# A decoder layer on one core: its first stage in four parts of two k tiles, with conversions inside it

**Trace summary.** One profiled execution on the slowest core, in us unless ns is written; L12 is line 12 of the kernel. 1 busy time (PEld: TensorE's weight loads), 2 busy tenths in 40 slices (PEclk: granted clock), 3 DMA queues, 4 the chain that ended last, 5 costly groups with the idle time before them and its releaser, 6 DMA issues. The chain is left out here.

```text
span 1867.3 us, 28890 instructions
## 1 busy us (share of the span) xinstructions
PE 1714.5 (92%) x8860; PEld 1329.4 (71%) x8861; DVE 1134.7 (61%) x1809; ACT 621.7 (33%) x784; POOL 592.1 (32%) x705
## 2 busy tenths in 40 slices
PE   5999999999999999999698999538999999999875
PEld 2777787777888899999577878426767677677532
DVE  4667666666767676667366877844456433346358
ACT  2333323333333322222131111014556443456334
POOL 0122221122222221122025466633344333334247
PEclk8899999999999999999899999759999999999988
DMA  7443344334333323332285444159999957579986
GB/s 257 163 137 107 115 148 136 124 132 137 102 97 90 91 63 92 99 102 70 70 251 184 135 133 134 63 165 321 341 338 378 375 197 242 170 273 361 354 336 237
DMA packets 171080, 341.68 MB, mean 183 GB/s; under 512 B 18836, under 2 KB 109748, under 8 KB 165983
## 3 DMA queue, kind: packets, MB, share of 16 engines
q1 hardware_dynamic: 148518, 285.35, 45.8%
q0 software_dynamic: 17648, 54.82, 7.9%
q10 hardware_dynamic: 4818, 0.26, 0.2%
HBM read 275.81 MB, written 64.58 MB: 182 GB/s over the span
## 5 line engine op out<-in xcount | busy, mean ns | idle before, releaser
L1532 DVE TENSOR_TENSOR w_gu_lo<-w_gu_raw,w_gu_hi (+1 forms) x64 | 146.5, 2292 | 144.6 <-ACT w_gu_hi L1525 134.2
L860 DVE TENSOR_TENSOR w_lo<-w_raw,w_hi 128x1024 fp32r<-128x1024 f32 x112 | 138.6, 1241 | 132.3 <-ACT w_hi L539 129.6
L651 POOL TENSOR_TENSOR o_r<-o_ms,neg_half 128x4 f32<-128x4 f32 (+1 forms) x16 | 16.8, 1052 | 634.6 <-DVEq L914 634.6
L685 PE MATMUL pr<-ua_hi,w_hi 128*128 128x512 f32 x448 | 185.0, 413 | 9.9 <-DVE ua_lo L865 9.9
L1961 PE MATMUL py<-w_dn_w,hhT 128*128 x400 | 183.7, 603 | 8.3 <-ACT hhT L1785 4.4
L685 PE MATMUL pr<-ub_hi,w_hi 128*128 128x288 f32 (+1 forms) x672 | 189.2, 336 | 0.0
L685 PE MATMUL pr<-ub_lo,w_hi 128*128 128x288 f32 (+1 forms) x672 | 183.8, 327 | 0.0
L685 PE MATMUL pr<-ub_hi,w_lo 128*128 128x288 f32 (+1 forms) x672 | 183.6, 327 | 0.0
L1929 PE MATMUL ph<-w_gu_hi,x_hi 128*128 (+1 forms) x400 | 180.1, 450 | 2.5 <-DVE x_lo L1825 2.5
L685 PE MATMUL pr<-ua_lo,w_hi 128*128 128x512 f32 x448 | 179.1, 400 | 0.0
L685 PE MATMUL pr<-ua_hi,w_lo 128*128 128x512 f32 x448 | 179.1, 400 | 0.0
(11 more groups left out here) (334 smaller groups left out, 3388.5 us busy)
## 6 DMA issues: line engine op xcount, KB each, us to landing
w_raw<-in_w_in SPq DMA_DIRECT2D x112, 512.0 KB, 4.1
w_gu_raw<-in_w_e_gate SPq DMA_DIRECT2D x32, 1024.0 KB
w_gu_raw<-in_w_e_up SPq DMA_DIRECT2D x32, 1024.0 KB
w_dn_w<-in_w_e_down SPq DMA_DIRECT2D x32, 1024.0 KB
w_mod<-in_w_mod_rest SPq DMA_DIRECT2D x16, 1024.0 KB
y_t<-y_scratch SPq DMA_DIRECT2D x16, 1024.0 KB, 8.6
w_ring<-in_w_mod_first SPq DMA_DIRECT2D x4, 2048.0 KB, 16.5
x_cols<-in_x_prompt_t SPq DMA_DIRECT2D x32, 256.0 KB, 4.8
```

The lines of the kernel that those rows point to most:

```text
L651: pool.tensor_tensor(o_r[:, 0:c], o_ms[:, 0:c], keep["neg_half"][:, 0:c], ALU.pow).then_inc(o_rs, 1)
L685: last = pe.matmul(pr[n % 2][:, a * 512:a * 512 + c], w[:, n % WS, k, :], x[:, k, a * c:(a + 1) * c], start=(k == 0 and m == 0), stop=(k = ...
L860: dve.tensor_tensor(w_lo[:, n % WS], w_raw[:, n % WRAW], w_hi[:, n % WS].bitcast(F32), ALU.subtract).then_inc(lo_done, 1)
L1532: dve.tensor_tensor(w_slot(keep["gu_lo"], s, lo, hi), w_slot(keep["gu_raw"], r, lo, hi), w_slot(keep["gu_hi"], s, lo, hi).bitcast(F32), AL ...
```

**Starting point.**

| what | value |
|---|---|
| median of 3 runs | 1866.45 us (1858.99 to 1866.88) |
| profiled execution: its own time, its span | 1868.97 us, 1867.3 us |
| busy share of TensorE, VectorE, ScalarE, GpSimd | 92%, 61%, 33%, 32% |
| idle time of TensorE ahead of the projection's matmuls on ua_hi (L685, 448 of them), nearly all ended by ua_lo of VectorE | 9.9 us |
| VectorE, the short vectors in the first block (L270 to L282) | 32.44 to 34.79 us |
| gather of one part (8 weight loads and matmuls of 9 columns, L216) | 1.06 us |
| conversion of one k tile: u_f, ua_hi (ScalarE), ua_lo (VectorE) | 0.80, 0.63, 0.69 us |
| low half of one weight tile (VectorE, L860) | 1.23 us |

**Computes.**

```python
mod = jax.nn.silu(c) @ w_mod + b_mod
shift1, scale1, gate1, shift2, scale2, gate2 = jnp.split(mod[:, None, :], 6, axis=-1)
u = x * (1.0 + scale1) + shift1
p = u @ w_in
cb, cc, cv, q, f, i, g = jnp.split(p, cuts, axis=-1)
y_conv, new_buf = _short_conv_mixer(cb, cc, cv, conv_buf, conv_w)
y_rec, new_s = _hgrn2_mixer(q, f, i, g, s0, lb, gnorm_w)
mix = jnp.concatenate([y_conv, y_rec], axis=-1) @ w_out
x = _layer_norm(ALPHA * x + gate1 * mix, ln_g[0], ln_b[0])
```

**Patch.** The columns of w_mod are laid out anew, so that each of the four parts holds shift and scale of two k tiles. After each part its two k tiles are modulated. Six of the eight k tiles of the first segment have a buffer of their own (`x_first`), are loaded between the parts of w_mod, and are converted inside the first block; so is the first weight tile in both halves, and the high half of the second. The converted tiles and their semaphores live across both blocks. The gather of a part comes directly behind its product. The eight small loads of short vectors become one load of a packed array, and the operations on them move to an earlier place in VectorE's program. The last two k tiles and the third weight tile are loaded in the first block too.

```diff
                 for c in range(NT_CH):
                     sp.dma_start(w_ring[:, c % WR].rearrange("p k n -> p (k n)"), io["w_mod_first"][c]).then_inc(w_in[c % WR], 16)
-                for k in range(XR):
-                    sp.dma_start(keep["x_cols"][:, k], io["x_prompt_t"][k * P:(k + 1) * P, 0:SP_TOK]).then_inc(keep["x_in"][k], 16)
-                for j in range(2):
-                    sp.dma_start(keep["w_raw"][:, j].rearrange("p k n -> p (k n)"), io["w_in"][0, j]).then_inc(keep["raw_in"][j], 16)
+                    if c < NT_CH - 1:
+                        load_first(2 * c)
+                        load_first(2 * c + 1)
+                for j in range(WRAW):
+                    sp.dma_start(w_raw[:, j].rearrange("p k n -> p (k n)"), io["w_in"][0, j]).then_inc(raw_in[j], 16)
+                    if j == 0:
+                        for k in range(XFIRST, KT):
+                            sp.dma_start(keep["x_cols"][:, k % XR], io["x_prompt_t"][k * P:(k + 1) * P, 0:SP_TOK]).then_inc(keep["x_in"][k % XR], 16)
...
+                def convert_first(k):
+                    act.wait_ge(x_first_in[k], 16)
+                    if k % 2 == 0:
+                        act.wait_ge(mod_rdy, k // 2 + 1)
+                    if k >= 2:
+                        act.wait_ge(u_rdy, k - 1)
+                    act.activation(u_f[:, k % 2, :], x_first[:, k, :], ACT.Identity, bias=modT[:, k, 0:1], scale=modT[:, KT + k, 0:1])
+                    act.drain()
+                    act.activation(ua_hi[:, k, :], u_f[:, k % 2, :], ACT.Copy).then_inc(u_act, 1)
+
+                for k in range(XFIRST):
+                    convert_first(k)
+                for j in range(2):
+                    act.wait_ge(raw_in[j], 16)
+                    act.activation(w_hi[:, j], w_raw[:, j], ACT.Copy).then_inc(hi_done, 1)
...
                 for c in range(NT_CH):
                     chunk(c)
-                    if c:
-                        gather(c - 1)
-                gather(NT_CH - 1)
+                    gather(c)
...
                 for c in range(NT_CH):
                     collect(c)
-                dve.wait_ge(cT_ps, 2 + NT_CH)
...
+                    if c == NT_CH - 1:
+                        dve.wait_ge(hi_done, 1)
+                        dve.tensor_tensor(w_lo[:, 0], w_raw[:, 0], w_hi[:, 0].bitcast(F32), ALU.subtract).then_inc(lo_done, 1)
+                    modulation_of(c)
+                    if c < NT_CH - 1:
+                        low_first(2 * c)
+                        low_first(2 * c + 1)
...
-                split_hi(0)
-                split_hi(1)
-                for q in range(KT):
+                for q in range(XFIRST, KT):
                     convert(q)
...
-                split_lo(0)
-                for q in range(KT):
+                for q in range(XFIRST, KT):
                     low_u(q)
-                    if q == 3:
-                        split_lo(1)
+                split_lo(1)
...
-    a["w_mod_first"] = w_mod[:, :, 0:2 * D].reshape(KT, P, -1, 512).transpose(2, 1, 0, 3).reshape(-1, P, KT * 512)
+    a["w_mod_first"] = w_mod[:, :, 0:2 * D].reshape(KT, P, 2, -1, 256).transpose(3, 1, 0, 2, 4).reshape(-1, P, KT * 512)
```

More of the change, by code:

```diff
@@ L15 @@
+import math
 from contextlib import ExitStack
@@ L71 @@
 WRAW = 3
+XFIRST = KT - 2
 OUTS = [((1, SEQ, D), "float32"), ((DEC_B, DEC_L, D), "float32"), ((1, 1, 2, CONV_DIM), "float32"),
@@ L112, in modulation_phase @@
         lbt = sb("lbt", [P, 8, HEADS])
+        x_first = sb("x_first", [P, XFIRST, SP_TOK])
+        u_f, w_hi, w_lo, w_raw, ua_hi, ua_lo = (keep[n] for n in ("u_f", "w_hi", "w_lo", "w_raw", "ua_hi", "ua_lo"))
+        hi_done, lo_done, u_act, u_rdy, raw_in = (keep[n] for n in ("hi_done", "lo_done", "u_act", "u_rdy", "raw_in"))
         blk_idx = sb("blk_idx", [P, CH // 2], I32)
@@ L126, in modulation_phase @@
         modT_ps, idx_rdy = sem("modT_ps"), sem("idx_rdy")
+        mod_rdy, lb_rdy = sem("mod_rdy"), sem("lb_rdy")
+        x_first_in = [sem("x_first_in%d" % k) for k in range(XFIRST)]
         evac0 = sem("b_quad_clear")
@@ L134, in _, with load_first @@
                 sp.dma_start(c_rows[1:NROW, :], io["c_sample"]).then_inc(c_in, 16)
+                def load_first(k):
+                    sp.dma_start(x_first[:, k], io["x_prompt_t"][k * P:(k + 1) * P, 0:SP_TOK]).then_inc(x_first_in[k], 16)
                 for c in range(NT_CH):
                     sp.dma_start(w_ring[:, c % WR].rearrange("p k n -> p (k n)"), io["w_mod_first"][c]).then_inc(w_in[c % WR], 16)
-                for k in range(XR):
-                    sp.dma_start(keep["x_cols"][:, k], io["x_prompt_t"][k * P:(k + 1) * P, 0:SP_TOK]).then_inc(keep["x_in"][k], 16)
-                for j in range(2):
-                    sp.dma_start(keep["w_raw"][:, j].rearrange("p k n -> p (k n)"), io["w_in"][0, j]).then_inc(keep["raw_in"][j], 16)
+                    if c < NT_CH - 1:
[6 more added lines that the diff above has]
+                            sp.dma_start(keep["x_cols"][:, k % XR], io["x_prompt_t"][k * P:(k + 1) * P, 0:SP_TOK]).then_inc(keep["x_in"][k % XR], 16)
             @block.scalar
@@ L144, in _ @@
                 act.dma_start(conv_rows[:, :], io["state_conv"][0].rearrange("b r c -> (b r) c")).then_inc(conv_in, 16)
+                act.dma_start(head_par[:, :, :].rearrange("p h c -> p (h c)"), io["head_rows"]).then_inc(small_in, 16)
                 act.wait_ge(c_in, 32)
@@ L147, in _ @@
                 act.wait_ge(evac0, 1)
[L148 to L155, removed]
+                for v in range(2):
+                    act.dma_start(b_quad[0:NROW, :].rearrange("p (c v n) -> p c v n", c=NT_CH, v=2)[:, :, v, :],
+                                  row_bcast(io["b_mod"][0, v * D:(v + 1) * D], NROW).rearrange("p (c n) -> p c n", c=NT_CH)).then_inc(b_in, 16)
+                act.wait_ge(lb_rdy, 1)
                 act.activation(lbt[:, 2, :], lbt[:, 1, :], ACT.Sigmoid)
                 act.activation(lbt[:, 3, :], lbt[:, 1, :], ACT.Sigmoid, scale=-1.0).then_inc(c_sigd, 1)
+                def convert_first(k):
[12 more added lines that the diff above has]
+                    act.activation(w_hi[:, j], w_raw[:, j], ACT.Copy).then_inc(hi_done, 1)
             @block.gpsimd
@@ L238, in _ @@
                 dve.tensor_copy(keep["conv_state_s"][:, :, :], ps_x[:, 0:HEADS * 16].rearrange("p (h r) -> p h r", h=HEADS)).then_inc(cT_rdy, 1)
+                dve.wait_ge(small_in, 16)
+                dve.tensor_tensor(lbt[:, 1, :], head_par[:, :, 0], head_par[:, :, 0], ALU.subtract).then_inc(lb_rdy, 1)
+                dve.wait_ge(c_sigd, 2)
+                dve.reciprocal(lbt[:, 4, :], lbt[:, 3, :])
+                dve.drain()
+                dve.tensor_tensor(lbt[:, 5, :], lbt[:, 2, :], lbt[:, 4, :], ALU.mult)
+                dve.drain()
+                dve.reciprocal(lbt[:, 6, :], lbt[:, 5, :])
+                dve.drain()
+                dve.tensor_tensor(lbt[:, 7, :], lbt[:, 5, :], lbt[:, 6, :], ALU.mult)
+                dve.drain()
+                dve.tensor_tensor(head_par[:, :, 0], lbt[:, 7, :], lbt[:, 7, :], ALU.subtract)
+                dve.drain()
+                dve.tensor_scalar(head_par[:, :, 1], head_par[:, :, 0], -1.0, 1.0, ALU.mult, ALU.add)
                 dve.wait_ge(idx_rdy, 1)
@@ L254, in _ @@
                 dve.memset(keep["conv_carry"][:, :, :], 0.0)
-                dve.wait_ge(b_in, 16)
+                dve.wait_ge(b_in, 32)
                 def collect(c):
@@ L261, in collect, with modulation_of @@
                     dve.tensor_tensor(mod_q[:, c % 2, :], ps_m[c % 2][:, :], b_quad[:, c * 512:(c + 1) * 512], ALU.add).then_inc(quad, 1)
+                def modulation_of(c):
+                    dve.wait_ge(cT_ps, 3 + c)
+                    at = 4 * c * NROW
+                    dve.tensor_copy(modT[:, 2 * c:2 * c + 2, :], ps_t[:, at:at + 2 * NROW].rearrange("p (k r) -> p k r", k=2))
+                    dve.tensor_scalar(modT[:, KT + 2 * c:KT + 2 * c + 2, :], ps_t[:, at + 2 * NROW:at + 4 * NROW].rearrange("p (k r) -> p k r", k=2),
+                                      1.0, None, ALU.add).then_inc(mod_rdy, 1)
@@ L263, in _, with low_first @@
+                def low_first(k):
+                    dve.wait_ge(u_act, k + 1)
+                    dve.tensor_tensor(ua_lo[:, k, :], u_f[:, k % 2, :], ua_hi[:, k, :].bitcast(F32), ALU.subtract).then_inc(u_rdy, 1)
                 for c in range(NT_CH):
                     collect(c)
-                dve.wait_ge(cT_ps, 2 + NT_CH)
-                dve.tensor_copy(modT[:, 0:KT, :], ps_t[:, 0:KT * NROW].rearrange("p (k r) -> p k r", k=KT))
-                dve.tensor_scalar(modT[:, KT:2 * KT, :], ps_t[:, KT * NROW:2 * KT * NROW].rearrange("p (k r) -> p k r", k=KT),
-                                  1.0, None, ALU.add)
@@ L301, in mixer_phase @@
         w_mod = sb("w_mod", [P, KT, MC])
-        u_f = sb("u_f", [P, 2, SP_TOK])
-        w_hi = sb("w_hi", [P, WS, KT, P], F32R)
```

(27 more changed lines are left out.)

**Estimate beforehand.** VectorE's chain was taken to bound the first stage: TensorE starts near 37.9 and 36 matmuls end near 49.4 instead of 58, 8.5 us saved (5 to 11 depending on the clock), giving 1858 us, 8 in 10 between 1852.5 and 1864.5.

**Outcome.** New time over old: 0.9946, so faster.

| | before | after |
|---|---|---|
| median of 20 runs | 1865.70 us (1858.78 to 1870.0) | 1853.91 us (1850.79 to 1861.15) |
| ratio of the two, 95% interval | | 0.9946 [0.9935, 0.9957] |
| profiled execution: its own time, its span | 1868.97 us, 1867.3 us | 1851.95 us, 1850.3 us |

The ratio is 10.1 us of 1865.7, with an interval from 8.0 to 12.1 us; the medians differ by 11.8 us. The two profiled executions lie 17 us apart because one is slower and the other faster than its median, so the traces are read here up to the end of the projections.

A forecast was written before the change was run, and what follows sets the result against it.

The forecast's parts named there:

- The sum for that part: First 58 us: TensorE starts near 37.9 without gaps, the 36 matmuls end near 49.4, 8.5 us saved.
- first collect: First stage, VectorE: short vectors now precede it, 15.36 plus 2.4, so it comes near 17.8 us.
- three rounds of VectorE: First stage: collect 0.69, gather 1.1, copies 0.4, two conversions about 3.6, 5.8 us each; three end near 35.1.
- 15 matmuls: Start of the projections: about 6.5 us at 0.43 us a matmul make 15; 21 more follow at about 0.24.
- the gather: In each VectorE round of the first stage, put at 1.1 us of the round's 5.8 us.
- Two readings: Kernel before: last part placed at 26.4 us, and some 36 matmuls issued by 58 us.
- The loads: First stage: 1.5 MB more ahead of the last part, about 3.7 us, landing near 30.2; VectorE's chain is longer.
- The rival: Earlier projections outrun weight loads; TensorE stalls, four projections at half clock lose about 18 us: 1876 us; slower by over 0.5%: 0.05.
- whatever start is saved there should shift the rest: From the second projection on: TensorE has no gaps (4.00 us busy in 4.00), so the early saving carries through.

**Why the prediction was right, and which term it lacked.**

The prediction was 1858 us in a range of 1852.5 to 1864.5; measured were 1853.91 us. Direction and range held. The saving was forecast as 8 us and came out as 10.1 by the ratio, 11.8 by the medians.

**Main cause: conversions hidden behind the loads.** With w_mod in four parts of two k tiles, six k tiles are modulated and split while later parts are still on their way, and TensorE then runs its first projections without gaps and soon at full clock. With the new first stage alone, the old place of the converted columns relative to the weights put back by unused bytes, the kernel took 1857.44 us against 1865.08 (ratio 0.9962, 7.1 us less). With the conversions in the first block but behind all four parts it took 1863.88 us against 1866.59 (ratio 0.9987, an interval that includes 1, although it has the faster matmuls told of below), and its 36th projection matmul came at 56.23, against 49.11 in the kernel after and 57.49 in the kernel before: the order between the parts carries the saving. An early full clock alone, kept up by extra matmuls in the kernel before, gave 1865.53 against 1866.59 (no difference clear of noise); those matmuls also took time of their own, so it does not price the clock.

**The sum for that part came out by errors that cancel, which is luck.** It said: first collect near 17.8, three rounds of VectorE of 5.8 us each (collect, gather, copies, two conversions), TensorE starts near 37.9, some 6.5 us at half clock make 15 matmuls, and the 36th ends near 49.4, 8.5 us saved. TensorE started at 39.25, no earlier than before (39.35). The first collect came at 17.01, but the rounds were 6.56, 5.73 and 6.56 us long. The term that was too small is the gather, put at 1.1 us: it took 1.88 us in three of the four parts. The term left out the half clock. Two of the slow gathers lie in a stretch at 0.50 (28 to 40 us). For the first, at 17.74, the windows show 1.00, but the product right behind it took 3.46 us, as one at 0.50 did (3.64), where one at full clock took 1.92 in the kernel before; so by its pace this stretch was at half clock too. (The windows can miss that: in another execution they show 1.00 from 40 to 44 us, where the projection matmuls start 0.43 us apart.) Two more executions of the same first stage bear this out: with the second and third gathers at 1.06 us TensorE started at 37.70, and with all four at some 1.88 it started at 40.01. On the other side the half clock lasted for nine projection matmuls, 4 us, not for 15 (eleven and twelve in those two executions), and from 43.21 on they came 0.23 us apart. Two readings were slightly off and change nothing: the last part's product began at 26.49 before, not 26.4, and the 36th matmul at 57.49, not 58.

The 36th was issued at 49.11, 8.38 us ahead of before. That is one pair of executions: the three with the new first stage had it at 48.03, 49.11 and 50.39, three with the old one at 53.75, 55.65 and 57.49. The means are 6.5 us apart, which fits the 7.1 us of the times.

**The loads were not what bound the rounds, as forecast.** The forecast took VectorE's chain to be longer than the loads. The last part's product began at 31.85 without any wait for a DMA, directly behind the gather of the part before, and every gather waited for VectorE's collect.

**The rival did not come.** It said that the earlier projections would outrun the weight loads and that TensorE would stall at half clock (1876 us). From 39 to 170 us TensorE waited 1.2 us in all, 0.8 of it for the barrier ahead of the first projection matmul, and from 44 us on its clock was full.

**The step that failed was the completeness of the sum: "whatever start is saved there should shift the rest".** The rest did not only shift, it became shorter. Because the converted columns of the first and third segment (ua) moved into memory that lives across both blocks, the matmuls on them went from 395 to 390 ns, and the lead grew from 8.38 to 12.65 us by the end of the projections. With 64 unused bytes ahead of ua and nothing else changed, the kernel before had the same 390 ns and took 1859.12 us against 1866.59 (ratio 0.9969, 5.8 us less with an interval from 3.0 to 8.4); in its trace 3.96 us belong to the pace. Those some 4 us are what the forecast lacked. 7.1 and 4 make 11.1, within the 8.0 to 12.1 us of the whole. They also put the result across the line: the forecast held a time within 0.5% likelier (0.55) than a faster one (0.40), and measured were 0.54%, with an interval (0.43 to 0.65%) that holds the line.

**What stays open.** The two profiled executions end 17 us apart, 4.4 us more than at the end of the projections; this part of the difference was not followed, since both executions stand off their medians. Nor is it shown what the packed load of the short vectors, and their earlier place, bring by themselves: the kernel with the conversions behind all four parts has them too and lost the lead, but with the parts in their new order they may carry some of the 7.1 us. Why the distance between columns and weights matters is open as well.

**What to carry to other kernels.**

If the first operands of a long matmul phase need work that depends on a streamed tensor, lay out the stream so that each part finishes some of them, and judge it by when the matmuls run without gaps at full clock, not by when the first one starts, and in more than one execution: here the same first stage gave the 36th matmul at 48.03 to 50.39 us. When a change moves tiles in memory, compare the mean time of instructions that it did not touch: 5 ns on each of 1,344 matmuls make 6.7 us, of which 4.3 reached the end of the projections, a third of this result. (In the third segment 3.4 us were saved between matmuls that follow each other directly, and 1.4 were lost again where other small matmuls stand between them; TensorE's waits for VectorE there grew from 2.5 to 3.1 us.) They can be had alone, by a few unused bytes, with no other change.

**What the runs showed that was not expected.**

- The pace of a 128x512 matmul depended on where its columns lie relative to its weights: start to start 0.227 us (median) when both begin at the same remainder modulo 256 bytes, 0.229 at a distance of 64, 0.233 at 192. Moving the weights (390 ns for ua and ub) did as much as moving the columns (390 ns for ua). For 512 columns a distance of 128 was not tried. For halves of 288 columns, which stood at distances 0 and 128 once the weights were moved, the last segment took 1.14 us longer than with 192 and 64, so equal remainders are not best for every shape. Why the distance matters stays open. The Trainium skill, "SBUF — State Buffer", section "Operand start alignment", asks no more than that an operand start at a multiple of its element size, and says that this is about legality, not speed; all these places do, and their times differ. Its section "SBUF: two separate sides" says that the only contention on the engine side is at the pair of ports that VectorE and GpSimd share, and that TensorE never waits for anyone there; the 5 ns here are no sign against that, since with 64 unused bytes alone the other engines had the same work.
- Kernels whose first stage is that of the kernel before reached the full clock at different times: 0.83 on the average of 56 to 60 us in the profiled execution before, but 1.00 in 52 to 56 with ua moved by 64 bytes, where the 36th matmul came at 53.75 instead of 57.49, although the first came only 0.34 us earlier. So a first stage with gaps varied by nearly 4 us in single executions. The kernel after and its variant with ua's old remainder, which start without gaps, both had 1.00 in 44 to 48.
- The small matmuls of the first stage (128x9, eight to a gather) followed the clock as well: 0.11 us apart at full clock, 0.21 at half, 1.06 or 1.88 us for a gather. In a chain in which every part waits for one gather, the first projection matmul came between 37.70 and 40.01 us in three executions of the same first stage.
